# A planner's order of weight splits and chain parts on ScalarE and VectorE

## The chip, the cores and the metric

The kernel runs on one core of a Trainium2 chip. The time is device microseconds of one execution; the kernel before is given by the median of three runs.

## The reference, cut to what matters

Two blocks of a network run one after the other on 256 tokens of width 1024 in fp32: a block of two layers (a feed-forward net before and after a gMLP mixer, then the same around an MLA attention whose keys and values are computed once in between), and a block of one layer with two attentions in parallel and a gate on each.

```python
def swiglu(n, w_gate, w_up, w_down):
    return (silu(n @ w_gate) * (n @ w_up)) @ w_down        # 1024 -> 2816 -> 1024

# first block, layer 0 with the gMLP, layer 1 with the MLA
h = h + 0.5 * rms_norm(swiglu(rms_norm(h, g), ...), g_post)   # f0, f2
h = h + rms_norm(mixer(rms_norm(h, g)), g_post)
h = h + 0.5 * rms_norm(swiglu(rms_norm(h, g), ...), g_post)   # f1, f3
# after layer 0: k_nope, k_rope, v = shared_kv(h)

# second block
x = x + 0.5 * swiglu_ffn(x, ...)                              # f4
(fq, fk, fv, ff, dq, dk, dv, iq, ik, iw, ga, gb) = split_columns(rms_norm(x) @ w_in)
o_a = fox_attention(norm(fq), norm(fk), fv, log_sigmoid(ff + b))      # logits + cumulative sums of log f
o_b = dsa_attention(norm(dq), norm(dk), dv, iq, ik, iw, rel_bias)     # top 64 keys by an index score
x = x + (sigmoid(ga) * (o_a @ w_a) + sigmoid(gb) * (o_b @ w_b)) @ w_out
x = x + 0.5 * swiglu_ffn(x, ...)                              # f5
```

## The kernel before

**Tiling.** The 256 tokens are two blocks of 128 (b = 0 and 1). The weights, 283 MB in fp32, come from HBM in 525 units of mostly 128 x 1024 numbers, in one fixed order on SyncE's queue into a ring of 5 (w_raw, RAW). Every product is done in a split form: a unit is w_hi + w_lo, where w_hi is the unit rounded to the matmul's fp32r type, by a copy on ScalarE (split_hi, L1240), and w_lo is w_raw − w_hi, on VectorE (split_lo, L1467). The two lie in a ring of 10 (SPLIT). The activations are split alike (nT_hi, nT_lo), and TensorE does x_hi·w_hi, x_hi·w_lo and x_lo·w_hi (product3, L956 to L958). A unit of 1024 columns is six such matmuls for one block of tokens; most units are used first for block 0 and, some units later, for block 1.

**Chains.** What lies between two products is a chain of parts on several engines. At the end of a net, for each block: post (squares on ScalarE, a mean on VectorE, L1560, a root on GpSimd, the weighting in two halves, L1569 and L1571), h_add (two halves, L1580 and L1582), and then, for each half of the columns, the next net's norm transpose nT (four transposes on TensorE, L946; the gained step on VectorE, L1488; nT_hi on ScalarE, L1251; the lo step on VectorE, L1494), while measure works out the norm's own scale (L1513). Inside a net there are silu and hT. In the attentions there are att0 (scores on TensorE; mask, maximum and sums on VectorE, L1740 to L1752), att1 (exponential on ScalarE, scaling on VectorE, L1759, L1761), att2 (transposes, copied by VectorE, L1767), att3 (the product with the values and the output's transpose); head_square, head_norm and head_turn for the heads' norms (L1877, L1886, L1888); top and sel for the sparse attention's choice of keys (MAX8 and MATCH_REPLACE8, L1862, L1864, then L1870, L1872).

**What sets the order.** Each engine executes its instructions in the order of its program, and that order is settled when the kernel is built, by a planner in Python (class Plan). It has a clock for each engine and a table PARTS with an estimated time for each part. Plan.group (and fill, for a few products of the attentions) goes through TensorE's units one by one. For each it makes sure that the unit is split (need), advances TensorE's clock, and then calls two functions. turn looks at the active chains and puts into the programs the parts that may go: a part on ScalarE or VectorE may go when its input is there and the engine's clock is at most 4.0 us ahead of TensorE's (0.8 for chains marked low). pump puts splits into the programs: a w_lo when w_hi is done and VectorE's clock is at most 3.0 us ahead with fewer than 3 units split and not begun, else at most 0.8; in the same way a w_hi on ScalarE. pass_time advances TensorE's clock by 0.25 us where it has nothing to do, with a turn. wait_for repeats that, with a pump, until what a unit needs is there.

So turn goes first and pump second, and whatever turn has put into VectorE's program stands ahead of the next w_lo.

**The programs.** dve_program, act_program and the others go through the plan's steps in order and put out the instructions of each cue. The semaphores follow from that order. SyncE's list of loads depends on the units alone.

Of the kernel before, what the change touches and what calls it, by code (L numbers as in the profile page):

```python
# [12 lines left out]
ACT = mybir.ActivationFunctionType  # L13
# [96 lines left out]
def matmuls(columns, n):  # L110
    return n * (columns / 2400 + 0.014)
# [24 lines left out]
    "lf2": [("DVE", 0.3), ("ACT", 1.6)], "lf3": [("DVE", 0.3)],  # L136
    "index": ([("PE", 0.9), ("ACT", 0.6)], [("PE", 0.96), ("ACT", 1.05)]), "index_sum": ([("DVE", 1.4)], [("DVE", 1.9)]),
    "top": ([("DVE", 0.6)], [("DVE", 0.9)]), "sel": [("DVE", 0.7)], "cum": [("PE", 0.3), ("DVE", 0.15)],
    "cumT": [("PE", 0.15), ("DVE", 0.3)], "head_square": [("ACT", 0.69), ("DVE", 0.85), ("POOL", 1.5)],
    "head_norm": [("DVE", 1.4)], "head_turn": [("PE", 0.44), ("ACT", 0.6)], "fv": [("ACT", 0.69)], "gate": [("ACT", 1.4)],  # L140
    "branch": ([("DVE", 1.4)], [("DVE", 2.9)]), "mT": [("PE", 0.44), ("ACT", 0.55), ("DVE", 0.64)],
}
# [6 lines left out]
SPLIT_US = {"ACT": 1.05, "DVE": 1.24}  # L149
# [46 lines left out]
class Plan:  # L196
# [92 lines left out]
    def may_go(self, c, cue):  # L289

        now, (engine, us) = self.clock["PE"], self.parts(cue)[c.part][:2]
        if c.part == 0 and cue[0] in TAKES and not self.pair_free():
            return False
        if STAGED.get(cue[0]) == c.part:
            former = self.staged[len(self.stage_of) % 2]
            if former is not None and former not in self.done:
                return False
        if engine == "PE":
            if cue[0] in TURNS and any(self.turn_free[(self.n_turns + k) % 2] > now for k in range(self.turns(cue))):
                return False  # L300
            return c.ready + HOP <= now
        return c.ready <= max(self.clock[engine], now) + 0.5 and self.clock[engine] <= now + (0.8 if c.low else 4.0)

    def turn(self, b=None):
        for c in list(self.active):
# [62 lines left out]
    def pump(self):  # L368

        now = self.clock["PE"]  # L370
        for _ in range(4):
            if self.n_split < self.n_hi:
                ahead = 3.0 if self.n_split - self.n_begun < 3 else 0.8
                if self.hi_done[self.n_split] <= max(self.clock["DVE"], now) + 0.4 and self.clock["DVE"] <= now + ahead:
                    self.split_lo()
            if self.room() and self.raw_room():
                j = self.n_hi
                ahead = 3.0 if j - self.n_begun < 4 else 0.8
                ready = max(self.loaded(j), self.use_done.get(j - SPLIT, 0.0))
                if ready <= max(self.clock["ACT"], now) + 0.5 and self.clock["ACT"] <= now + ahead:  # L380
                    self.split_hi()
# [27 lines left out]
    def group(self, g):  # L409
        n = len(g.units)  # L410
        lag = n if g.lag is None else min(g.lag, n)
        order = g.order or []
        for i in range(0 if g.order else n + lag):
            if i < n:
                order.append((0, i))
            if i >= lag:
                order.append((1, i - lag))
        for b, i in order:
            if g.units[i] == min(g.last_unit(p[4]) for p in g.pieces[-1] + g.pieces[0]):
                self.finish(b)  # L420
            if i == 0:
                while not self.pair_free():
                    self.pass_time()
                self.take_pair((*g.name, b), g.emptied_by(b))
            self.wait_for(*{arrival(b, kt)[0] for kt, _, _, _, _, _, arrival in g.pieces[i]})
            self.step((g, b, i))
            self.need(g.units[i])
            us = sum(matmuls(width, 3) for _, _, _, width, _, _, _ in g.pieces[i])
            self.clock["PE"] = max(self.clock["PE"], self.split_done[g.units[i]]) + us
            if b == 1:  # L430
                self.used([(g.units[i], None)])
            if i == n - 1:
                self.chain(b, *g.chain(b))
            self.turn()
            self.pump()

# [47 lines left out]
def build(nc, d, out):  # L484
    ctx = ExitStack()
    with ctx:
# [144 lines left out]
        plan = Plan()  # L631
# [141 lines left out]
        def fill(units, cue, last=False):  # L773

            def work_():
                while cue[0] in TAKES and not plan.pair_free():
                    plan.pass_time()
                plan.step()
                for j, _ in units:
                    plan.need(j)  # L780
                plan.place(cue, plan.split_done[units[-1][0]])
                if last:
                    plan.used(units)
                plan.turn()
                plan.pump()
            return work_
# [1296 lines left out]
```

## Time and profile before

| | |
|---|---|
| median of 3 runs | 1651.86 us (1651.04, 1651.86, 1653.71) |
| the profiled execution | 1652.49 us |
| its span | 1650.7 us |
| mean granted clock of TensorE | 0.987 |
| busy: TensorE, VectorE, ScalarE, GpSimd | 97%, 59%, 47%, 5% |
| moved | 285 MB, 173 GB/s on the mean |

The span runs from the first to the last instruction. Where the profile says that an engine waits, it names the line whose end released it. A granted clock below 1 means that TensorE ran a part of that stretch at its lower level.

### The profile page before, as it was taken

What the parts mean: (1) busy time and instruction counts of PE and PEld (TensorE: products, weight loads), DVE (VectorE), ACT (ScalarE), POOL (GpSimd) and SP (SyncE); (2) the same over time, 40 slices, a digit from 0 to 9 for tenths busy, and PEclk for the clock granted to TensorE, in tenths of its full rate; (3) what the DMA queues carried; (4) which work ended last, traced back from release to release, by engine and by line L of the source; (5) the groups of instructions that cost most, each with busy time, mean ns of one, the idle gap of its engine ahead of it and who ended that gap; (6) DMA issues with size and microseconds to landing.
All of it is one profiled execution on the core that took longest, in us unless ns stands there. A gap on an engine that the chain in (4) does not pass through costs nothing.

```text
span 1650.7 us, 19832 instructions
## 1 busy us (share of the span) xinstructions
PE 1596.9 (97%) x7758; PEld 1314.5 (80%) x7758; DVE 965.9 (59%) x1247; ACT 777.0 (47%) x1021; POOL 76.9 (5%) x127
## 2 busy tenths in 40 slices
PE   7999979999999899999989999999999889999998
PEld 5888868888888788887868888888887667888887
DVE  6554567656563765536666563755447876665543
ACT  5444444455452544536545452644446435454431
POOL 2000011000000100001000000000002210000000
PEclk9999989999999899999999999999999989999999
DMA  7654546556564555544346564565455332655541
GB/s 253 210 187 169 185 156 215 203 168 206 177 204 147 166 174 183 198 160 147 121 140 206 185 197 158 175 201 191 166 184 147 116 114 83 226 178 190 179 169 74
DMA packets 129996, 285.16 MB, mean 173 GB/s; under 512 B 15522, under 2 KB 30112, under 8 KB 129904
## 3 DMA queue, kind: packets, MB, share of 16 engines
q1 hardware_dynamic: 126784, 275.37, 49.7%
q0 software_dynamic: 2640, 7.59, 1.7%
q8 instruction: 62, 1.02, 0.2%
q10 hardware_dynamic: 480, 0.93, 0.2%
q14 instruction: 30, 0.25, 0.0%
HBM read 282.78 MB, written 1.06 MB: 172 GB/s over the span
## 4 chain that ended last, share of the span: by engine, by line
PE 82%; issue 11%; DVE 4%; ACT 1%; DMA 1%; POOL 1%; SPq 0%; DVEq 0%; POOLq 0%; ACTq 0%
PE ps L956 25%; PE ps L958 25%; PE ps L957 25%; PE ps L946 4%; DVE w_lo L1467 1%; PE ps L1173 1%; DMA g_v<-in_gmlp_w_s 1%; PE ps L1026 0%; PE ps L1143 0%; PE ps L1139 0%; DMA w_raw<-in_ffn_w_up 0%; PE ps L1126 0%; POOL stat L2012 0%; DVE stat L1742 0%; PE ps L1136 0%
## 5 line engine op out<-in xcount | busy, mean ns | idle before, releaser
L1467 DVE TENSOR_TENSOR w_lo<-w_raw,w_hi 128x1024 fp32r<-128x1024 f32 (+2 forms) x525 | 630.4, 1217 | 428.3 <-ACT w_hi L1240 423.4
L1240 ACT ACTIVATE w_hi<-w_raw 128x1024 fp32r<-128x1024 f32 (+2 forms) x525 | 546.6, 1053 | 480.5 <-PE ps L958 454.0
L956 PE MATMUL ps<-w_hi,nT_hi 128*128 128x512 f32 (+2 forms) x1504 | 581.8, 387 | 19.3 <-DVE w_lo L1467 11.4
L958 PE MATMUL ps<-w_hi,nT_lo 128*128 128x512 f32 (+2 forms) x1504 | 569.1, 378 | 0.0
L957 PE MATMUL ps<-w_lo,nT_hi 128*128 128x512 f32 (+2 forms) x1504 | 568.1, 378 | 0.0
L956 PEld LDWEIGHTS ps<-w_hi,nT_hi 128*128 128x128 f32 x1504 | 287.1, 191 | 74.6 <-DVE w_lo L1467 15.9
L958 PEld LDWEIGHTS ps<-w_hi,nT_lo 128*128 128x128 f32 x1504 | 286.9, 191 | 53.0
L957 PEld LDWEIGHTS ps<-w_lo,nT_hi 128*128 128x128 f32 x1504 | 287.4, 191 | 47.7
L956 PE MATMUL ps<-w_hi,f_hT_hi 128*128 128x512 f32 x528 | 209.3, 396 | 0.0
L958 PE MATMUL ps<-w_hi,f_hT_lo 128*128 128x512 f32 x528 | 208.4, 395 | 0.0
L957 PE MATMUL ps<-w_lo,f_hT_hi 128*128 128x512 f32 x528 | 208.2, 394 | 0.0
L958 PEld LDWEIGHTS ps<-w_hi,f_hT_lo 128*128 128x128 f32 x528 | 99.0, 188 | 23.5
L957 PEld LDWEIGHTS ps<-w_lo,f_hT_hi 128*128 128x128 f32 x528 | 99.1, 188 | 23.0
L956 PEld LDWEIGHTS ps<-w_hi,f_hT_hi 128*128 128x128 f32 x528 | 99.0, 188 | 22.7
L1246 ACT ACTIVATE f_hT_hi<-ps 128x512 fp32r<-128x512 f32 (+1 forms) x72 | 40.5, 563 | 75.2 <-PE ps L946 75.2
L1274 ACT ACTIVATE f_th<-ps,stat 128x512 f32<-128x512 f32 (+1 forms) x72 | 47.1, 654 | 46.5 <-PE ps L958 46.4
L1475 DVE SCALAR_TENSOR_TENSOR f_hT_lo<-ps,f_hT_hi 128x512 fp32r<-128x512 f32 (+1 forms) x72 | 46.5, 646 | 36.0 <-ACT f_hT_hi L1246 34.7
L1551 DVE SCALAR_TENSOR_TENSOR f_th<-f_th,stat,ps 128x512 f32<-128x512 f32 (+1 forms) x72 | 50.3, 699 | 25.9 <-ACT f_th L1274 25.9
L1960 POOL TENSOR_TENSOR stat<-stat,half 128x1 f32<-128x1 f32 x20 | 15.8, 788 | 909.7 <-DVE stat L1560 849.1
L1251 ACT ACTIVATE nT_hi<-gained 128x512 fp32r<-128x512 f32 x40 | 25.2, 631 | 63.9 <-DVE gained L1488 63.5
L1488 DVE TENSOR_TENSOR gained<-ps,gcol 128x512 f32<-128x512 f32 (+1 forms) x44 | 29.7, 678 | 36.5 <-PE ps L946 34.5
L946 PE MATMUL ps<-cst,f_th 128*128 128x128 f32 x264 | 40.6, 272 | 0.4 <-DVE f_th L1551 0.4
(289 smaller groups left out, 1028.0 us busy)
## 6 DMA issues: line engine op xcount, KB each, us to landing
w_raw<-in_ffn_w_gate SPq DMA_DIRECT2D x264, 256.0 KB, 3.0
w_raw<-in_ffn_w_up SPq DMA_DIRECT2D x264, 256.0 KB, 3.5
w_raw<-in_ffn_w_down SPq DMA_DIRECT2D x132, 512.0 KB, 3.9
w_raw<-in_w_in SPq DMA_DIRECT2D x36, 512.0 KB, 3.6
w_raw<-in_gmlp_w_in SPq DMA_DIRECT2D x32, 512.0 KB, 4.9
w_raw<-in_gmlp_w_out SPq DMA_DIRECT2D x16, 512.0 KB, 4.5
w_raw<-in_mla_w_o SPq DMA_DIRECT2D x8, 512.0 KB, 4.1
w_raw<-in_w_out SPq DMA_DIRECT2D x8, 512.0 KB, 4.6
```

The costliest lines, as they stand in the source:

```text
L946: ins = e.transpose(bank(i, n * P, P)[0:t.shape[1], :], t, ident[0:t.shape[0], 0:t.shape[0]])
L956: e.matmul(dst, x[0], w[0], start=start, stop=False, skip_group_check=True)
L957: e.matmul(dst, x[0], w[1], start=False, stop=False, skip_group_check=True)
L958: return e.matmul(dst, x[1], w[0], start=False, stop=stop, skip_group_check=True)
L1240: e.activation(w_hi[:, j % SPLIT, 0:a * w], w_raw[:, j % RAW, 0:a * w], ACT.Copy).then_inc(hi_made.sem, hi_made.mark(j))
L1246: e.activation(dst[0][:, kt0:kt0 + n, cols(b)], src, ACT.Copy, scale=scale).then_inc(hi_out.sem, hi_out.mark(event))
L1251: e.activation(dst[0][:, kt0:kt0 + n, cols(b)], g, ACT.Copy).then_inc(hi_out.sem, hi_out.mark(event))
L1274: e.activation(th[f][:, b, 0:g.n], G, ACT.Silu, scale=r_(b)).then_inc(tanh_made.sem, tanh_made.mark(("silu", f, s, b)))
L1467: e.tensor_tensor(w_lo[:, j % SPLIT, 0:a * w], w_raw[:, j % RAW, 0:a * w], hi.bitcast(F32), ALU.subtract).then_inc(lo_made.sem, lo_made.ma ...
L1475: e.scalar_tensor_tensor(out=dst[1][:, kt0:kt0 + n, cols(b)], in0=src, scalar=scale, in1=dst[0][:, kt0:kt0 + n, cols(b)].bitcast(F32), op0 ...
L1488: e.tensor_tensor(g, src, gain, ALU.mult).then_inc(tbank.sem(event), 1)
L1551: e.scalar_tensor_tensor(out=th[f][:, b, 0:n], in0=th[f][:, b, 0:n], scalar=r_(b), in1=two[1][:, 0:n], op0=ALU.mult, op1=ALU.mult).then_in ...
```

## The change

In Plan.group and in fill, pump is called a first time ahead of turn when fewer than 3 units are split and not begun (split_ahead). In may_go the horizon for chain parts on ScalarE and VectorE is 1.6 us instead of 4.0 in that case; it stays 0.8 for low chains and has no bearing on GpSimd. In PARTS the root of head_square on GpSimd is entered with 2.9 us instead of 1.5.

```diff
@@ PARTS
-    "cumT": [("PE", 0.15), ("DVE", 0.3)], "head_square": [("ACT", 0.69), ("DVE", 0.85), ("POOL", 1.5)],
+    "cumT": [("PE", 0.15), ("DVE", 0.3)], "head_square": [("ACT", 0.69), ("DVE", 0.85), ("POOL", 2.9)],
@@ Plan.may_go
-        return c.ready <= max(self.clock[engine], now) + 0.5 and self.clock[engine] <= now + (0.8 if c.low else 4.0)
+        ahead = 0.8 if c.low else 4.0 if self.split_ahead() >= 3 or engine not in SPLIT_US else 1.6
+        return c.ready <= max(self.clock[engine], now) + 0.5 and self.clock[engine] <= now + ahead
+
+    def split_ahead(self):
+
+        return self.n_split - self.n_begun
@@ Plan.pump
-                ahead = 3.0 if self.n_split - self.n_begun < 3 else 0.8
+                ahead = 3.0 if self.split_ahead() < 3 else 0.8
@@ Plan.group
                 self.chain(b, *g.chain(b))
+            if self.split_ahead() < 3:
+                self.pump()
             self.turn()
             self.pump()
@@ fill
                 if last:
                     plan.used(units)
+                if plan.split_ahead() < 3:
+                    plan.pump()
                 plan.turn()
                 plan.pump()
```

No instruction is added or taken away but one load of a ScalarE function table. Rows move on PE, DVE, ACT and POOL. Line numbers in the changed file are 9 higher in the engines' programs (L1467 is L1476, L1488 is L1497, L1494 is L1503, L1740 is L1749). Three places on VectorE, whose splits TensorE waits for:

The start of the run, from the lo step of the first norm's transposes; x2 or x3 counts equal rows in succession, ang and turn are the angles of the rotary table, gcol the gain columns. The first row shown of the split (L1467) is w_lo.4, the last w_lo.5:

```order
L1494 TENSOR_TENSOR nT_lo<-gained,nT_hi 128x4x128 x2
L1467 TENSOR_TENSOR w_lo<-w_raw,w_hi 128x1024
L1513 TENSOR_SCALAR stat<-stat 128x1 x2
L1500 COPY gcol<-ps 128x70
L1517 CAST pos<-pos_i 128x2
L1522 TENSOR_SCALAR ang<-invf,pos 128x32
L1524 TENSOR_SCALAR turn<-ang 128x32
L1526 TENSOR_SCALAR turn<-turn 128x32
L1533 SCALAR_TENSOR_TENSOR ang<-turn,ang 128x32 x3
L1536 TENSOR_SCALAR ang<-ang 128x32
L1538 TENSOR_SCALAR ang<-ang 128x32
L1467 TENSOR_TENSOR w_lo<-w_raw,w_hi 128x1024
```

In the changed kernel, from w_lo.2:

```order
L1476 TENSOR_TENSOR w_lo<-w_raw,w_hi 128x1024
L1503 TENSOR_TENSOR nT_lo<-gained,nT_hi 128x4x128 x2
L1476 TENSOR_TENSOR w_lo<-w_raw,w_hi 128x1024
L1522 TENSOR_SCALAR stat<-stat 128x1
L1476 TENSOR_TENSOR w_lo<-w_raw,w_hi 128x1024
L1497 TENSOR_TENSOR gained<-ps,gcol 128x512
L1476 TENSOR_TENSOR w_lo<-w_raw,w_hi 128x1024
L1503 TENSOR_TENSOR nT_lo<-gained,nT_hi 128x4x128
L1476 TENSOR_TENSOR w_lo<-w_raw,w_hi 128x1024
L1522 TENSOR_SCALAR stat<-stat 128x1
L1509 COPY gcol<-ps 128x70
```

What moved: four w_lo (.3 to .6) stand ahead of gcol, pos and the angles, where before two (.3, .4) did and .5 stood behind the first run of angles.

The entry of f1, whose norm's transposes (gained, nT_lo) and post and h_add (ps, h) of the net's predecessor, the gMLP, fall among the last units of the gMLP's output product. Before, from w_lo.118 to w_lo.121:

```order
L1467 TENSOR_TENSOR w_lo<-w_raw,w_hi 128x1024
L1488 TENSOR_TENSOR gained<-ps,gcol 128x512
L1467 TENSOR_TENSOR w_lo<-w_raw,w_hi 128x1024 x2
L1494 TENSOR_TENSOR nT_lo<-gained,nT_hi 128x4x128
L1560 TENSOR_SCALAR stat<-stat 128x1
L1569 SCALAR_TENSOR_TENSOR ps<-ps,post_g 128x512
L1571 SCALAR_TENSOR_TENSOR ps<-ps,post_g 128x512
L1580 SCALAR_TENSOR_TENSOR h<-ps,stat,h 128x512
L1582 SCALAR_TENSOR_TENSOR h<-ps,stat,h 128x512
L1513 TENSOR_SCALAR stat<-stat 128x1
L1467 TENSOR_TENSOR w_lo<-w_raw,w_hi 128x1024
```

In the changed kernel, from the row behind w_lo.117:

```order
L1497 TENSOR_TENSOR gained<-ps,gcol 128x512
L1503 TENSOR_TENSOR nT_lo<-gained,nT_hi 128x4x128
L1497 TENSOR_TENSOR gained<-ps,gcol 128x512
L1569 TENSOR_SCALAR stat<-stat 128x1
L1503 TENSOR_TENSOR nT_lo<-gained,nT_hi 128x4x128
L1578 SCALAR_TENSOR_TENSOR ps<-ps,post_g 128x512
L1580 SCALAR_TENSOR_TENSOR ps<-ps,post_g 128x512
L1589 SCALAR_TENSOR_TENSOR h<-ps,stat,h 128x512
L1591 SCALAR_TENSOR_TENSOR h<-ps,stat,h 128x512
L1476 TENSOR_TENSOR w_lo<-w_raw,w_hi 128x1024 x4
L1522 TENSOR_SCALAR stat<-stat 128x1
```

What moved: w_lo.118 to .121 stand together behind the whole chain of block 1, where before .118 to .120 stood inside it.

The second mixer, inside the attentions; x_sel and x_top are the sparse attention's choice, x_p the probabilities, x_oa the output of the first attention, work with x_hg a head norm. Before, from w_lo.430 to w_lo.431:

```order
L1467 TENSOR_TENSOR w_lo<-w_raw,w_hi 128x1024
L1862 MAX x_top<-x_sel 128x8
L1864 MATCH_REPLACE x_sel<-x_top,x_sel 128x256
L1870 TENSOR_SCALAR x_sel<-x_sel 128x256
L1872 TENSOR_TENSOR x_sel<-x_sel,cst 128x256
L1759 RECIPROCAL stat<-stat 128x4
L1761 TENSOR_TENSOR x_p<-x_p,stat 128x1024
L1767 COPY x_p<-ps 128x512
L1886 TENSOR_TENSOR work<-ps,stat 128x512
L1888 TENSOR_TENSOR work<-work,x_hg 128x512
L1467 TENSOR_TENSOR w_lo<-w_raw,w_hi 128x1024
```

In the changed kernel, from the row ahead of w_lo.430 to the two behind .431:

```order
L1484 SCALAR_TENSOR_TENSOR x_oa_lo<-ps,x_oa_hi 128x2x128
L1476 TENSOR_TENSOR w_lo<-w_raw,w_hi 128x1024
L1895 TENSOR_TENSOR work<-ps,stat 128x512
L1897 TENSOR_TENSOR work<-work,x_hg 128x512
L1476 TENSOR_TENSOR w_lo<-w_raw,w_hi 128x1024
L1749 TENSOR_TENSOR x_p<-ps,cst 128x1024
L1751 TENSOR_REDUCE stat<-x_p 128x4
L1753 TENSOR_SCALAR stat<-stat 128x4
L1759 TENSOR_TENSOR stat<-stat,x_cum 128x4
L1761 TENSOR_TENSOR stat<-x_cum,stat 128x4
L1776 COPY x_p<-ps 128x512
L1476 TENSOR_TENSOR w_lo<-w_raw,w_hi 128x1024 x2
```

What moved: between w_lo.430 and .431 the choice of keys and the parts x_p are gone and two rows of a head norm are left; the next attention part stands behind .431 and ahead of .432.

## Rows read from the trace of the kernel before

**Rows 1.** The page, part 1: busy time, share of the span, instructions, by engine.
```profile
PE 1596.9 (97%) x7758; PEld 1314.5 (80%) x7758; DVE 965.9 (59%) x1247; ACT 777.0 (47%) x1021; POOL 76.9 (5%) x127
```

**Rows 2.** What TensorE waits for: total us, times, longest.
```profile
PE ps L956 <- DVE w_lo L1467: 12.0, 8, 4.0
PE ps L946 <- DMA g_v<-in_gmlp_w_s: 9.3, 1, 9.3
PE ps L956 <- DVE nT_lo L1494: 6.7, 5, 2.3
...
PE ps L956 <- ACT m_kT L1333: 1.5, 1, 1.5
```

**Rows 3.** Windows: stretch, length, busy by engine (instructions), granted clock, DMA share, GB/s.
```profile
11.00:25.40 14.40, 10.99 (x39) 8.06 (x40) 12.56 (x29) 12.23 (x16) 1.93 (x6) 1.00 0.75 261
25.40:28.90 3.50, 3.50 (x10) 2.51 (x9) 3.19 (x13) 1.56 (x2) 0.00 (x0) 0.51 0.48 150
351.00:380.00 29.00, 29.00 (x136) 23.70 (x135) 20.04 (x28) 16.46 (x25) 2.96 (x5) 1.00 0.43 132
545.00:587.00 42.00, 35.76 (x172) 30.12 (x171) 30.71 (x58) 21.54 (x35) 6.55 (x11) 0.88 0.41 131
753.00:791.00 38.00, 35.87 (x198) 30.33 (x197) 30.05 (x50) 25.50 (x43) 4.70 (x11) 1.00 0.47 158
1041.00:1069.00 28.00, 28.00 (x133) 22.96 (x133) 22.20 (x31) 17.95 (x27) 3.90 (x8) 1.00 0.53 169
1256.00:1294.00 38.00, 32.83 (x178) 24.91 (x178) 28.98 (x88) 22.16 (x34) 8.17 (x7) 1.00 0.28 97
1294.00:1335.00 41.00, 39.45 (x212) 29.22 (x210) 31.68 (x66) 22.65 (x46) 5.49 (x4) 1.00 0.40 129
1335.00:1360.00 25.00, 19.56 (x95) 14.18 (x93) 17.39 (x28) 5.94 (x14) 2.74 (x2) 0.80 0.31 103
```

**Rows 4.** VectorE's groups of instructions: count | busy, mean ns | idle before.
```profile
L1467 DVE TENSOR_TENSOR w_lo<-w_raw,w_hi 128x1024 fp32r<-128x1024 f32 x512 | 617.9, 1223 | 425.1 <-ACT w_hi L1240 420.2
...
L1488 DVE TENSOR_TENSOR gained<-ps,gcol 128x512 f32<-128x512 f32 x42 | 28.8, 690 | 35.2 <-PE ps L946 34.5 <-issue 0.7
L1494 DVE TENSOR_TENSOR nT_lo<-gained,nT_hi 128x512 fp32r<-128x512 f32 x40 | 27.4, 687 | 5.9 <-ACT nT_hi L1251 5.6
L1580 DVE SCALAR_TENSOR_TENSOR h<-ps,stat,h 128x512 f32<-128x512 f32 x12 | 9.0, 751 | 1.4
...
L1569 DVE SCALAR_TENSOR_TENSOR ps<-ps,post_g 128x512 f32<-128x512 f32 x12 | 8.3, 690 | 0.0
```

**Rows 5.** Timeline of TensorE: start, length, line, operation [idle before <-releaser].
```profile
24.48 0.50 PE L956 MATMUL ps<-w_hi,nT_hi 128*128 128x512 f32 x1 [2.04 <-DVE w_lo L1467]
...
1337.12 0.63 PE L956 MATMUL ps<-w_hi,nT_hi 128*128 128x512 f32 x1
1337.54 0.63 PE L957 MATMUL ps<-w_lo,nT_hi 128*128 128x512 f32 x1
...
1341.17 0.50 PE L956 MATMUL ps<-w_hi,nT_hi 128*128 128x512 f32 x1 [1.37 <-DVE w_lo L1467]
1341.51 0.39 PE L957 MATMUL ps<-w_lo,nT_hi 128*128 128x512 f32 x1
1341.74 0.40 PE L958 MATMUL ps<-w_hi,nT_lo 128*128 128x512 f32 x1
...
1347.22 0.79 PE L956 MATMUL ps<-w_hi,nT_hi 128*128 128x512 f32 x1 [3.96 <-DVE w_lo L1467]
```

**Rows 6.** Timeline of VectorE at the entry of f1.
```profile
362.35 1.22 DVE L1467 TENSOR_TENSOR w_lo<-w_raw,w_hi 128x1024 fp32r<-128x1024 f32 x1
...
365.19 2.35 DVE L1467 TENSOR_TENSOR w_lo<-w_raw,w_hi 128x1024 fp32r<-128x1024 f32 x2
```

**Rows 7.** Timeline of VectorE near the end of the second mixer.
```profile
1339.90 1.22 DVE L1467 TENSOR_TENSOR w_lo<-w_raw,w_hi 128x1024 fp32r<-128x1024 f32 x1
...
1345.95 1.22 DVE L1467 TENSOR_TENSOR w_lo<-w_raw,w_hi 128x1024 fp32r<-128x1024 f32 x1
```

## The prediction

> **What bounds the kernel now.** I read the page first: TensorE is busy for 97% of the span, VectorE for 59%, ScalarE for 47% [rows 1]. The span is therefore TensorE's own work plus what it idles, 1650.7 − 1596.9 = 53.8 us, of which 4.4 lie after its last instruction. The change alters no instruction's size and adds none, it only moves rows on PE, DVE, ACT and POOL. So it can change three things: TensorE's idle time, the time that TensorE spends at the low granted clock, and that tail. The list of what TensorE waits for says whom it waits for [rows 2]: 12.0 us, in 8 waits, for w_lo, VectorE's half of a weight split; 6.7 us for the last step of a norm's transpose (nT_lo), and single waits for attention steps. The longest wait for a transfer, 9.3 us for g_v, is no matter of VectorE's order.
>
> VectorE idles for 41% and yet is what TensorE waits for: a matter of order within a few microseconds, not of the amount of work. The windows show where [rows 3]. In the entry of a feed-forward net in the middle of the run (351 to 380, 1041 to 1069) TensorE has no idle time at all. At the start (11 to 25.4) 3.4 us of 14.4 are idle, at the entry of the shared keys and values (545 to 587) 6.2 of 42, at the MLA entry (753 to 791) 2.1, and in the second mixer (1256 to 1360) 5.2 + 1.55 + 5.4 = 12.2 us, with 1.37 and 3.96 in its two last waits for w_lo [rows 5]. In the 3.5 us behind the start, in the keys and values and at the mixer's end the granted clock is below 1, down to 0.51, the lower of its two levels, 1.2 of 2.4 GHz [rows 3]. Rows of TensorE at both levels show the price: matmuls of one kind stand 0.23 us apart at the higher level and 0.43 at the lower [rows 5], so half of what runs at the lower level is lost.
>
> **The prices** are the means of VectorE's rows [rows 4]: w_lo 1.22 us, the gained and the lo step of a norm transpose 0.69 each, post in two halves of 0.69 and h_add in two of 0.75. TensorE takes 6 × 0.23 = 1.38 us for a unit [rows 5]. VectorE is thus 0.16 us faster than TensorE per unit and catches up slowly: whatever is put ahead of a w_lo is given back over eight units for one w_lo.
>
> **Part 1, a split goes ahead of the chains when under three are in stock.** *Start.* TensorE is idle for 3.4 us of 14.4, the last 2.04 before unit 5 for its w_lo [rows 5], and then runs for 3.5 us at 0.51 of the clock [rows 3]. On VectorE the steps of the second half's transposes stand ahead of w_lo.3 and .4, and the gain columns and a run of angle arithmetic ahead of w_lo.5, with two more runs ahead of .6; in the new order w_lo.4 to .6 have one step of 0.69 at most between them and the angles come behind. I leave 1.15 us of the idle (the second half's transposes now come a little late) and give the low clock back: −3.4 + 1.15 − 3.5/2 = **−4.0** (if the low stretch stays: −2.2; if no wait is left: −5.1). *Entry of the gMLP:* the transposes go behind the last down unit and the load of g_v's weights is issued about half a unit earlier, in front of the 9.3 us wait: **−0.5** (0 to −1).
>
> *Entry of f1 (units 111 to 123).* Here nothing waits now. VectorE's rows alternate splits with the chain of the second token block: one w_lo at 362.35, two more at 365.19 behind the gained step, then the lo step, post and h_add [rows 6]. In the new order the chain stands together: gained, lo, gained, mean, lo, post, h_add and only then four w_lo in a row. The reason is the plan's own count: at that point more than three are in stock, and the block then empties the stock in one go. Counted from the end of unit 113 on TensorE, VectorE must do the last gained (0.36 us of transposes ahead of it), 0.63 of ScalarE in between, lo, post, h_add and w_lo.118: 0.36 + 0.69 + about as much on ScalarE + 0.69 + 1.38 + 1.50 + 1.22 = 6.5 us. TensorE reaches unit 118 after four units, 4 × 1.38 = 5.5. So it waits about 1.0 us. Five w_lo and two transposes later it waits again, about 0.8: **+1.8** (0 to +3). *Entry of f4* (1041 to 1069) has the same two lists: **+1.8** (0 to +3). *Entry of f3:* no row moves that anyone waits for: 0. *Shared keys and values:* the same bunching, but its transposes now come earlier, and part of the waits for nT_lo [rows 2] goes: **−0.9** (−2 to +1).
>
> *MLA entry (units 251 to 263).* The 2.1 us of now, 1.5 for m_kT [rows 2] and the rest for a w_lo, go. New ones: the norm's transpose of the second block about 0.45; unit 254, whose w_lo is now behind post and h_add, 1.2; the small query steps 0.35 and 0.5; the first rotary query product, which stands behind five w_lo instead of three, about 2.5. Together 5.0 − 2.1 = **+2.9** (0 to +4.5).
>
> **Part 2, chain parts keep to 1.6 us when under three are in stock.** This and part 1 act together in the second mixer. Its longest waits are a queue on VectorE, not a lack of it: between the w_lo that begins at 1339.90 and the next, at 1345.95, VectorE has ten rows without idle and does the top-k (MAX8, MATCH_REPLACE8), softmax and gate steps of branches whose results nobody on TensorE needs yet, and TensorE stands for 3.96 us [rows 5, 7]. In the new order w_lo.430 and .431 have two steps of 0.7 us between them (L1895, L1897), the last top-k rounds go behind w_lo.436, and no run of attention steps of over 3 us stands ahead of a w_lo in need. What goes: 12.2 us of idle, and the low clock of 1335 to 1360, 0.80 on the mean: 0.20 × 25 = 5.0 us, less 0.4 for the idle within it = 4.6. What comes, walked in the new order with the durations of now: the cumulative sums for the forget gate wait 1.3 (lf3 is later), the turn of the first fox keys 2.0 (its norm now stands behind two sums), that of fox queries 0.8, of the sparse queries 0.9, small ones 0.4, in all 5.4; and one stretch at the low clock of the kind seen now, 1.5. Net −16.8 + 6.9 = **−10** (−15 where only small waits replace them, 0 where every removed microsecond comes back on att2 or head_turn).
>
> A word of the Trainium skill on this: "TensorE: Matmul & The Clock Gate", section "HAM oscillation — how this bites in real kernels", says that a gap lets the clock fall and that the stretch after it loses half its length. The pace of 0.43 against 0.23 agrees with the half. But here the fall at 1336 has no long idle gap before it, only a stretch of small matmuls; by the page alone the 1.6 us there would not be given back by fewer gaps, and the stage would come to −8.4.
>
> **Part 3, head_square at 2.9 on GpSimd.** It only makes the plan believe that head norms come later: two pairs of POOL's rows change places, and head norms go behind other work. Its price is in the 2.0 us above. One table load of ScalarE is saved at the start and lies in its slack (47% busy): 0. SyncE's list of loads is the same.
>
> **Sum.** −4.0 − 0.5 + 1.8 − 0.9 + 2.9 + 0 + 1.8 − 10 = **−8.9**. The profiled execution took 1652.5 (span 1650.7 plus 1.8 around it), so 1643.6; the median of the runs is 0.6 lower, which gives **1643.0**.
>
> **The rivals.** *(a) The bunching costs more than the mixer gains.* Whether chains put together starve TensorE is decided at four entries that are gapless or nearly so. At their upper ends they cost 3 + 3 + 4.5 + 1 = 11.5. Against them stand −2.2 and −0.5 at the start and, if attention gains only half, −5: +3.8, 1655.6. It decides from a mixer gain of under 7 us with upper ends everywhere. For it: a packed chain of lo, post, h_add is 3.6 us of VectorE, in which TensorE uses up 2.6 units of stock. Against: the upper ends need all four together. *(b) The wait only passes on in the mixer.* VectorE is busy 29.0 + 31.7 + 17.4 = 78 of 104 us from 1256 to 1360, TensorE 92 [rows 3]; if head_turn and att2 wait for what w_lo no longer waits for, the mixer gives nothing: −8.9 + 10 = +1, 1653, no change. Against: the parts moved back (top-k, sparse softmax) stand in the new order behind the whole first branch. *(c) The new waits bring low clock of their own.* Now the clock falls in stretches that hold gaps of 2 us and more [rows 3, 5]; the new order has three such gaps (MLA entry, fox keys, keys and values), 1.7 us each: about +4.5, 1647.5. *(d) The plan's order changes but VectorE is late all the same*, because a w_lo that is placed early waits for its w_hi: then the start and the mixer give half each, 1650. "TensorE: Matmul & The Clock Gate" in the Trainium skill (section "Architectural detail: the array is 16× 32×32, not 1× 128×128") says that ScalarE and VectorE are strictly first in, first out; by it a w_lo that waits holds the chains behind it. The mixer has no such wait now: both w_lo begin without idle ahead of them [rows 7].
>
> **How the numbers follow.** Chances: forecast 0.58 (own range 1637 to 1648), (c) 0.15, (d) 0.07, (b) 0.11, (a) 0.09. Measurement can tell about 0.2%, 3.3 us. Faster than 1648.6: 0.57 of the forecast, 0.12 of (c), 0.02 of (d) = 0.71. Within: 0.01 + 0.03 + 0.05 + 0.08 + 0.01 = 0.18. Slower than 1655.2: 0.03 of (b) and 0.08 of (a) = 0.11. The range of 8 in 10 leaves out (a), most of (b), and what lies under the forecast's lower end: 1636 to 1651.5.
>
> **What would show it.** Right: no TensorE wait for w_lo over 1 us between 11 and 30 us; the clock near 1 from 25 to 29; TensorE idle of 5 to 7 us in the second mixer instead of 12.2, on the cumulative sums and head turns; new waits of about 1 us for w_lo at units 118 and 343 and for the MLA entry 5 us in all. Wrong: entries without new waits (the walk is too harsh, the time is nearer 1637), or waits of 3 us and more on head_turn and att2 (b).

## The result and the profile after

| | before | changed |
|---|---|---|
| median (4 runs each) | 1651.99 us | 1635.2 us (1634.05 to 1637.3) |
| ratio, 95% interval | | 0.9899 (0.9881 to 0.9916) |
| the profiled execution, its span | 1652.49, 1650.7 us | 1637.30, 1635.5 us |
| the same kernel in a later comparison | 1652.92 us | 1633.53 us, ratio 0.9883 (0.9868 to 0.9897) |

The changed kernel is 16.8 us faster; 9 were forecast, and 1635.2 lies 0.8 us under the range. The profiled execution is the slowest of its four. The page's head and its busy times:

```profile
span 1635.5 us, 19831 instructions
...
PE 1592.9 (97%) x7758; PEld 1311.4 (80%) x7758; DVE 967.6 (59%) x1247; ACT 772.9 (47%) x1020; POOL 84.1 (5%) x127
```

TensorE is busy for 4.0 us less than in [rows 1]: its instructions are the same, so that is time at the low clock that is gone. The other 11.2 of the span's 15.2 us are idle time. What TensorE waits for (total us, times, longest):

```profile
PE ps L965 <- DVE nT_lo L1503: 9.0, 7, 4.1
...
PE ps L955 <- DMA g_v<-in_gmlp_w_s: 5.3, 1, 5.3
PE ps L965 <- DVE w_lo L1476: 5.1, 7, 1.9
...
PE ps L955 <- DVE work L1897: 2.3, 2, 1.5
```

Against [rows 2], w_lo falls from 12.0 to 5.1 us. But the wait for g_v's load falls from 9.3 to 5.3, which by the prediction no order on VectorE should change, and nT_lo grows from 6.7 to 9.0. The windows (stretch, length, busy by engine, granted clock, DMA share, GB/s), to be read beside [rows 3]; the same work stands 3 to 15 us earlier, so that the bounds of the stretches differ:

```profile
11.00:25.40 14.40, 12.57 (x47) 9.39 (x48) 12.45 (x22) 11.16 (x15) 2.29 (x6) 1.00 0.92 307
25.40:28.90 3.50, 3.50 (x17) 2.91 (x16) 3.35 (x8) 1.46 (x2) 0.63 (x2) 1.00 0.93 287
347.00:378.00 31.00, 29.62 (x137) 23.56 (x136) 23.29 (x31) 19.25 (x28) 4.66 (x5) 1.00 0.43 143
538.00:580.00 42.00, 36.84 (x183) 31.25 (x182) 31.69 (x53) 23.15 (x40) 6.52 (x11) 0.92 0.44 138
747.00:787.00 40.00, 36.02 (x195) 29.62 (x194) 31.77 (x50) 23.71 (x39) 6.99 (x10) 1.00 0.52 170
1037.00:1067.00 30.00, 28.96 (x135) 23.06 (x134) 23.97 (x32) 17.61 (x26) 4.82 (x6) 1.00 0.52 173
1252.00:1290.00 38.00, 35.90 (x198) 28.48 (x196) 30.80 (x90) 24.03 (x36) 9.54 (x9) 1.00 0.36 119
1290.00:1331.00 41.00, 40.13 (x209) 29.51 (x208) 30.46 (x54) 19.69 (x43) 4.75 (x6) 0.94 0.40 124
1331.00:1356.00 25.00, 25.00 (x137) 19.91 (x136) 21.05 (x44) 14.54 (x30) 0.00 (x0) 0.96 0.42 135
```

The start idles 1.8 us instead of 3.4 and keeps its clock. The f1 and f4 entries, gapless before, idle 1.4 and 1.0 us; the keys and values 5.2 instead of 6.2; the MLA entry 4.0 in 40 us; the second mixer 2.1 + 0.9 + 0 instead of 12.2.

Where a given unit of weights ends on TensorE tells what each place is worth. The units are the same in all kernels, so the difference between two traces at the end of unit 65, 106, 172, 242, 332, 404 and at the span's end splits the whole. For example unit 65 ends at 207.5 us before and 203.8 after: the start gives −3.7. Each row of the table is one trace.

| us, profiled runs against the kernel before | start | gMLP entry | f1 | keys, values | MLA | f4 | 2nd mixer | span |
|---|---|---|---|---|---|---|---|---|
| forecast | −4.0 | −0.5 | +1.8 | −0.9 | +2.9 | +1.8 | −10 | −8.9 |
| changed | −3.7 | −3.3 | +1.6 | −2.3 | +2.5 | +1.8 | −11.7 | −15.2 |
| changed, second trace | −4.7 | −4.6 | +1.6 | −2.8 | +3.6 | +1.6 | −14.9 | −20.2 |
| pump first only | −2.6 | −3.9 | +1.6 | −2.3 | +1.8 | +1.8 | −12.4 | −16.1 |
| horizon only | −0.8 | +0.4 | 0.0 | −0.1 | +0.8 | 0.0 | −9.2 | −8.9 |
| mixer only | +0.1 | −0.4 | −0.2 | 0.0 | 0.0 | 0.0 | −13.2 | −13.7 |
| weight loads held | +1.7 | −3.5 | −0.2 | −0.1 | +0.1 | 0.0 | −0.7 | −2.7 |
| splits ahead of the turn | −4.0 | −3.9 | +1.7 | −2.4 | +4.0 | +1.8 | −14.8 | −17.6 |
| entries as before | −4.0 | −4.5 | 0.0 | −2.4 | +0.7 | 0.0 | −11.6 | −21.9 |
| root as before | −4.1 | −2.9 | +1.6 | −2.4 | +2.7 | +1.6 | −12.5 | −16.0 |
| gMLP entry as before | −3.1 | +0.3 | +1.6 | −2.2 | +2.4 | +1.6 | −11.7 | −11.0 |
| pump first under 5 | −2.9 | −0.1 | +0.1 | −4.2 | +7.0 | −0.1 | −12.1 | −12.4 |
| both under 5 | −3.9 | −0.2 | −0.2 | −4.2 | +3.7 | −0.1 | −12.3 | −17.1 |
| by place | −4.3 | −3.8 | −0.2 | −4.0 | 0.0 | 0.0 | −11.7 | −24.0 |

The start scatters by more than a microsecond with one order (+1.7 in a kernel whose order there is before's): it holds the first loads. Elsewhere, places where the order is before's are within 0.4 us of zero, except where the clock fell in one trace and not in the other: −0.7 in the mixer of the held loads, and +0.7 at the MLA of the entries as before, where the granted clock of 50 us behind the entry is 0.93 and before 0.97. Two traces of the changed kernel differ by 1.3 us at the gMLP, 1.1 at the MLA and 3.2 in the mixer.

### The profile page after: what moved, and what is told of

Its sections match the earlier page's. It is cut to its first block, busy times and chain, and to the rows that moved or that the text cites. A ratio compares the mean times of both kernels' runs of the same rounds, so it can differ in the third digit from the quotient of the medians.

```text
span 1635.5 us, 19831 instructions
## 1 busy us (share of the span) xinstructions
PE 1592.9 (97%) x7758; PEld 1311.4 (80%) x7758; DVE 967.6 (59%) x1247; ACT 772.9 (47%) x1020; POOL 84.1 (5%) x127
## 4 chain that ended last, share of the span: by engine, by line
PE 81%; issue 11%; DVE 4%; ACT 2%; DMA 1%; POOL 1%; SPq 0%; DVEq 0%; POOLq 0%; ACTq 0%
PE ps L965 25%; PE ps L967 25%; PE ps L966 25%; PE ps L955 4%; DVE w_lo L1476 1%; PE ps L1182 1%; DMA w_raw<-in_ffn_w_up 1%; PE ps L1035 0%; PE ps L1148 0%; PE ps L1152 0%; DMA g_v<-in_gmlp_w_s 0%; DVE nT_lo L1503 0%; PE ps L1135 0%; ACT work L1294 0%; POOL stat L1962 0%
## 5 line engine op out<-in xcount | busy, mean ns | idle before, releaser
L1476 DVE TENSOR_TENSOR w_lo<-w_raw,w_hi 128x1024 fp32r<-128x1024 f32 (+2 forms) x525 | 630.4, 1217 | 434.3 <-ACT w_hi L1249 428.5
L1497 DVE TENSOR_TENSOR gained<-ps,gcol 128x512 f32<-128x512 f32 (+1 forms) x44 | 29.6, 677 | 29.9 <-PE ps L955 28.2
```

The costliest lines, as they stand in the source:

```text
L1476: e.tensor_tensor(w_lo[:, j % SPLIT, 0:a * w], w_raw[:, j % RAW, 0:a * w], hi.bitcast(F32), ALU.subtract).then_inc(lo_made.sem, lo_made.ma ...
L1497: e.tensor_tensor(g, src, gain, ALU.mult).then_inc(tbank.sem(event), 1)
```

## The experiments

**The changed kernel again.** No edit.

> The changed kernel once more, for a second trace. Theory A: the load of g_v's weights is short (6.8 us from issue to landing, wait of 5.3 us) because VectorE's order keeps w_lo.70 to .73 behind the first turn of g_v, so that the ring of raw weights stays full and SyncE issues only two loads in that stretch instead of five. Then it is short again, 6.5 to 7.2 us, and the time is 1634 to 1637. Rival B: the load's length is chance; then it lies anywhere from 6.8 to 10.3 us and the time with it, up to 1639.

1633.53 us (1632.3 to 1635.4); TensorE waits 5.3 us for g_v again and the load took 6.8 us. That speaks against rival B; the kernels below with this order at the place bear it out (6.6 to 7.1 us). The mixer differs: −14.9 instead of −11.7 with the same order. The windows of this trace over the same stretch of the mixer show why:

```profile
1250.00:1288.00 38.00, 35.91 (x198) 28.61 (x197) 30.77 (x91) 24.05 (x36) 9.56 (x9) 1.00 0.37 120
1288.00:1329.00 41.00, 40.13 (x220) 29.65 (x220) 32.04 (x56) 21.23 (x45) 4.90 (x6) 1.00 0.40 129
1329.00:1354.00 25.00, 25.00 (x143) 19.41 (x142) 21.86 (x49) 14.27 (x32) 0.00 (x0) 1.00 0.40 127
```

Busy and idle are those of the first trace (2.1 + 0.9 + 0 idle), but the clock is 1.00 where the first trace has 0.94 and 0.96. At the same place in both, the score products of the first attention end and a transpose follows, without idle time ahead; in the first trace:

```profile
1304.26 1.13 PE L1148 MATMUL ps<-x_ncumT,cst 8*128 8x256 f32 x4
1305.32 0.79 PE L955 MATMUL ps<-cst,x_p 128*128 128x128 f32 x4
1305.76 0.78 PE L965 MATMUL ps<-w_hi,nT_hi 128*128 128x512 f32 x1
1306.33 0.63 PE L966 MATMUL ps<-w_lo,nT_hi 128*128 128x512 f32 x1
1306.76 0.63 PE L967 MATMUL ps<-w_hi,nT_lo 128*128 128x512 f32 x1
```

and in the second:

```profile
1302.40 1.13 PE L1148 MATMUL ps<-x_ncumT,cst 8*128 8x256 f32 x4
1303.45 0.65 PE L955 MATMUL ps<-cst,x_p 128*128 128x128 f32 x4
1303.86 0.48 PE L965 MATMUL ps<-w_hi,nT_hi 128*128 128x512 f32 x1
1304.18 0.40 PE L966 MATMUL ps<-w_lo,nT_hi 128*128 128x512 f32 x1
1304.41 0.40 PE L967 MATMUL ps<-w_hi,nT_lo 128*128 128x512 f32 x1
```

Then matmuls of one kind stand 0.43 us apart in the first and 0.23 in the second. Two such stretches are what the first trace has more of in the mixer, 3.2 us. One order gives both, so the order alone doesn't decide them, and they are a good part of the 5 us by which runs of the changed kernel scatter.

**The parts alone.**

```diff
# pump first only: horizon and root as before
-        ahead = 0.8 if c.low else 4.0 if self.split_ahead() >= 3 or engine not in SPLIT_US else 1.6
+        ahead = 0.8 if c.low else 4.0
# horizon only: pump after turn, root as before
-            if self.split_ahead() < 3:
-                self.pump()
```

> Only the first call of pump ahead of turn; horizon 4.0 and the root at 1.5 as before. VectorE's order is then that of the changed kernel at the entry of the gMLP, in the keys and values, nearly so at f1 and f4, and differs at the start, the MLA entry and in the second half of the second mixer. Theory A: g_v's load is short again (6.8 us, -3.5), keys and values -2.4, f1 and f4 +1.8 each, MLA +2; the start -2 and the mixer -5 of its -11: about 1644. Rival C (the shorter horizon does it all): no gain in the mixer, 1650 or above.

1636.94 us, ratio 0.9901 (0.9887 to 0.9916): the forecast of 1644 was far off. The mixer gave all of its gain, −12.4, not −5.

> Only the shorter horizon of 1.6 us; pump after turn, the root at 1.5. VectorE's order moves at the start, a little at the MLA entry and from unit 412 in the second mixer; the entries of gMLP, f1, f4 and the keys and values stay as before. Theory A: g_v's load stays at about 10.3 us, no new waits at f1 and f4; the start -3 and the mixer -6: about 1643. Rival C (pump first does it all): 1650 or above.

1644.51 us, ratio 0.9949 (0.9932 to 0.9966), 1.5 us above what was expected, but all of it in the mixer (−9.2); the start gave −0.8 instead of −3. In 104 us of the mixer TensorE idles 12.2 us before, 3.0 in the changed kernel, 2.9 with pump first alone and 7.4 with the horizon alone. Of the 8.2 us of waits for w_lo there, pump first alone leaves none and the horizon alone 1.0, with new waits for other steps. So both parts take away the same waits, and they do not add up there: −12.4 and −9.2 make −11.7 to −14.9. Of the horizon's −9.2 us, 4.8 are idle time; the granted clock of the 104 us is 0.98 with it and 0.95 before. Pump first brings nearly everything else: start, gMLP, keys and values, and the losses at the three entries. The shorter horizon on top of it is worth 3.4 us in the medians of one comparison (1636.94 to 1633.53), but 1.7 against the first four runs of the changed kernel; 1 to 2 lie at the start, which scatters as much, and the rest can't be placed within the scatter of the mixer's clock. Rival C fell in both forms.

```diff
# root as before
-"head_square": [("ACT", 0.69), ("DVE", 0.85), ("POOL", 2.9)]
+"head_square": [("ACT", 0.69), ("DVE", 0.85), ("POOL", 1.5)]
```

> The changed kernel with head_square's root entered at 1.5 as before; the order differs only between units 421 and 451 of the mixer. If the entry of 2.9 matters, the two waits for head norms there (1.5 and 0.8 us) become longer, by 2 to 4 us: 1637 to 1639. If it does not matter: 1635.

1634.62 us, ratio 0.9881 (0.9865 to 0.9898): the entry of 2.9 us makes no difference that shows. By itself, without the two other parts, it wasn't tried.

**Do the places add up?** The rules from unit 405 on only, and then the rules off at three entries only:

```diff
# mixer only
-        ahead = 0.8 if c.low else 4.0 if self.split_ahead() >= 3 or engine not in SPLIT_US else 1.6
+        ahead = 0.8 if c.low else 4.0 if self.n_begun < 405 or self.split_ahead() >= 3 or engine not in SPLIT_US else 1.6
...
-            if self.split_ahead() < 3:
+            if self.n_begun >= 405 and self.split_ahead() < 3:
# entries as before: near() is false for units 105 to 127, 244 to 289, 335 to 353
-        ahead = 0.8 if c.low else 4.0 if self.split_ahead() >= 3 or engine not in SPLIT_US else 1.6
+        ahead = 0.8 if c.low else 4.0 if self.split_ahead() >= 3 or not self.near() or engine not in SPLIT_US else 1.6
...
-            if self.split_ahead() < 3:
+            if self.near() and self.split_ahead() < 3:
```

> All three parts, but the first two only from unit 405 on, so that VectorE's order is before's up to there and the changed kernel's from there. Theory A (places add up): the second mixer alone gives -11.3, about 1640.6, with idle time in the mixer of 3 us instead of 12; g_v's load 10.3 us. Rival D (the mixer's gain hangs on the phase with which the weight loads come in from the places ahead): the gain differs from -11 by more than 2 us.

1639.63 us, ratio 0.9918 (0.9903 to 0.9933), g_v's wait 9.0 us. The mixer gave −13.2, between the two traces of the changed kernel (−11.7 and −14.9): within the scatter of the clock it doesn't depend on what lies ahead.

> The changed kernel with both rules off at units 105 to 127, 244 to 289 and 335 to 353: VectorE's order there is before's (f1, MLA, f4), elsewhere the changed kernel's. Theory A (places add up): the entries give back 2.1 + 2.8 + 1.8 = 6.7 us, time 1628 to 1629. Rival D (what is saved comes back as other waits, or the entries' losses come from elsewhere): above 1632.

1630.68 us, ratio 0.9859 (0.9845 to 0.9874), faster than the changed kernel, and 1.7 us above the upper end of what adding up gave. f1 and f4 lose nothing now, and the MLA 0.7, which is the clock named above: with the same order there the last kernel below loses nothing. So the losses at the entries come from the new order there. How, VectorE's rows of the changed kernel show for f1 (the lo step, post, h_add and then four w_lo in one group):

```profile
359.00 0.69 DVE L1497 TENSOR_TENSOR gained<-ps,gcol 128x512 f32<-128x512 f32 x1 [0.94 <-PE ps L955]
...
360.39 0.69 DVE L1503 TENSOR_TENSOR nT_lo<-gained,nT_hi 128x512 fp32r<-128x512 f32 x1 [0.31 <-ACT nT_hi L1260]
361.00 0.69 DVE L1578 SCALAR_TENSOR_TENSOR ps<-ps,post_g 128x512 f32<-128x512 f32 x1
361.60 0.69 DVE L1580 SCALAR_TENSOR_TENSOR ps<-ps,post_g 128x512 f32<-128x512 f32 x1
362.40 0.75 DVE L1589 SCALAR_TENSOR_TENSOR h<-ps,stat,h 128x512 f32<-128x512 f32 x1
363.07 0.74 DVE L1591 SCALAR_TENSOR_TENSOR h<-ps,stat,h 128x512 f32<-128x512 f32 x1
363.73 4.62 DVE L1476 TENSOR_TENSOR w_lo<-w_raw,w_hi 128x1024 fp32r<-128x1024 f32 x4
```

and TensorE's two waits that follow:

```profile
365.00 0.50 PE L965 MATMUL ps<-w_hi,nT_hi 128*128 128x512 f32 x1 [0.55 <-DVE w_lo L1476]
...
372.02 0.47 PE L965 MATMUL ps<-w_hi,nT_hi 128*128 128x512 f32 x1 [0.39 <-DVE nT_lo L1503]
```

The four w_lo follow one another from 363.73; the first of them, unit 118's, ends near 364.9, and TensorE begins unit 118 at 365.00 after 0.55 us of idle. In [rows 6] the two w_lo of 365.19 stand ahead of post and h_add. For f4 TensorE's waits are the same two (0.55 and 0.38 us); for the MLA the rows aren't shown here.

**Why g_v's load got short.** In the kernel before, three weight loads come in beside g_v's 1024 KB, which are issued at 207.83 us and have landed at 218.16: one issued at 205.21, two at 208.03 and 209.16 (a fourth, earlier one lands 0.3 us behind g_v's issue). The load takes 10.3 us (DMA issues of 204 to 218.2 us: count, KB each, us from issue to landing):

```profile
w_raw<-in_gmlp_w_in SPq DMA_DIRECT2D x3, 512.0 KB, 4.4
g_v<-in_gmlp_w_s POOLq DMA_DIRECT2D x1, 1024.0 KB, 10.3
```

In the changed kernel none does (202 to 211 us):

```profile
g_v<-in_gmlp_w_s POOLq DMA_DIRECT2D x1, 1024.0 KB, 6.8
```

SyncE issues a load when a raw buffer is free, and it is free when the w_lo of the unit in it is done. VectorE's timeline of the changed kernel says why none is: between the lo step of the transposes and the first turn of g_v there is no w_lo at all, and the next one follows the turn.

```profile
205.71 0.69 DVE L1503 TENSOR_TENSOR nT_lo<-gained,nT_hi 128x512 fp32r<-128x512 f32 x1 [0.31 <-ACT nT_hi L1260]
...
208.39 0.74 DVE L1591 SCALAR_TENSOR_TENSOR h<-ps,stat,h 128x512 f32<-128x512 f32 x1
212.18 0.69 DVE L1610 TENSOR_TENSOR g_wsT<-ps,cst 128x512 f32<-128x512 f32 x1 [3.05 <-PE ps L955]
212.79 2.35 DVE L1476 TENSOR_TENSOR w_lo<-w_raw,w_hi 128x1024 fp32r<-128x1024 f32 x2
```

The test on the kernel before, where no other row moves:

```diff
# weight loads held (SyncE's program of the kernel before)
                 if j >= RAW:
                     e.wait_ge(lo_made.sem, lo_made.after(j - RAW))
+                if j == 75:
+                    e.wait_ge(ws_in.sem, ws_in.after("ws"))
```

> The kernel before with one wait more: SyncE holds the load of unit 75 and all behind it until g_v's weights have landed. VectorE's order is untouched. Theory A (the weight loads take bandwidth from g_v's load): its load goes from 10.3 to about 7 us, the wait from 9.3 to 6, the time to about 1648.5. Rival B (chance, or the load's length set by its own descriptors): 10 us still, 1652.

1649.61 us, ratio 0.9976 (0.9966 to 0.9986): 4.1 us faster, with VectorE's order untouched. The load alone:

```profile
g_v<-in_gmlp_w_s POOLq DMA_DIRECT2D x1, 1024.0 KB, 6.7
```

That VectorE's own work beside the load makes it slow is out too: while it comes in, VectorE is busy for 2.03 us in the kernel before and for 2.03 here, and for 4.21 in the changed kernel, whose load is short.

> The changed kernel, but w_lo.70 to .73 stand ahead of the first turn of g_v on VectorE, so that raw buffers come free and SyncE issues weight loads beside g_v's. Theory A: g_v's load is 9 to 10.5 us again, the time 1638 to 1639. Rival B: 6.8 us, 1635 as the changed kernel.

```diff
# splits ahead of the turn (Plan.may_go of the changed kernel)
+        if cue[0] == "ws_turn" and engine == "DVE" and self.n_split < 74:
+            return False
```

1636.34 us, ratio 0.9896 (0.9881 to 0.991), and the load took 6.6 us: the forecast failed. The edit missed its aim. The four w_lo did stand ahead of the turn, but still behind the transposes, post and h_add, so that the first weight load was issued at 209.97 us, 0.5 us before g_v's weights had landed. It isn't the turn, then, that keeps the loads back, but all of the chain of the gMLP's entry. So the entry as a whole was put back:

```diff
# gMLP entry as before: near() as above, false for units 55 to 74
+        return not 55 <= self.n_begun < 75
```

> The changed kernel with both rules off from unit 55 to 74, so that VectorE's order at the entry of the gMLP is before's (w_lo.70 to .72 ahead of the norm's last transpose) and the changed kernel's elsewhere. Theory A (g_v's load is slow where weight loads run beside it): SyncE issues units 75 to 77 from 2.6 us ahead of g_v's load to 1.3 us behind it, the load takes 10 us again, and the place gives back 3.5: 1637 to 1638. Rival B (what shortens the load is the earlier start of the whole stretch): 6.8 us and 1634.

1640.33 us, ratio 0.9922 (0.9907 to 0.9937), 12.3 us under the kernel before of the same comparison. The changed kernel was 16.8 and 19.4 under it, so 4.5 to 7.1 us are lost where about 3.5 were expected. In the trace the place's gain is gone (+0.3, so 3.6 to 4.9 of the loss are there); the rest lies at the start and in the mixer, within what these scatter with one order. The load is slow beside weight loads again (202 to 215.3 us):

```profile
g_v<-in_gmlp_w_s POOLq DMA_DIRECT2D x1, 1024.0 KB, 10.4
...
w_raw<-in_gmlp_w_in SPq DMA_DIRECT2D x3, 512.0 KB, 6.2
```

**A bound of 5 instead of 3.**

> The changed kernel with pump called first when under 5 (not 3) units are in stock; the horizon's bound stays at 3. At f1 w_lo.118 to .120 then stand between the transposes' steps instead of behind post and h_add. If the losses at f1, f4 and MLA come from chain parts put ahead of splits while the stock is 3 to 5, they go, -1.7 -1.7 -2: about 1629 to 1630, as with the entries left as before. If splits put earlier only push the chains back, the waits come on nT_lo instead: 1634 or above.

> Both rules with the bound at 5 instead of 3. The entries as in the run with pump first under 5, but chain parts keep to 1.6 us most of the time; in the mixer heads' norms and score parts then come later. If the mixer is bound by splits: 1629. If chain parts are what is late there by now (waits for a head norm of 1.5 and 0.8 us are left): 1633 to 1637.

```diff
# pump first under 5; both under 5 has the horizon's 3 at 5 too
-            if self.split_ahead() < 3:
+            if self.split_ahead() < 5:
```

1639.48 us, ratio 0.9921 (0.9906 to 0.9936), and 1637.63 us, 0.9911 (0.9894 to 0.9927): both above the hoped 1629 to 1630, the second also 0.6 us above its other range. f1 and f4 lose nothing and the keys and values gain 4.2, as splits stand between the chains there. But the gMLP's gain is gone, for two reasons. Two weight loads are still coming in beside g_v's, which takes 8.5 and 8.9 us. And TensorE goes into the wait earlier, because the last four transposes of the norm and the gMLP's first unit (1.4 us) now stand behind it, so that it waits 8.8 and 9.3 us. The second kernel's rows of 201 to 213 us:

```profile
g_v<-in_gmlp_w_s POOLq DMA_DIRECT2D x1, 1024.0 KB, 8.9
...
w_raw<-in_gmlp_w_in SPq DMA_DIRECT2D x2, 512.0 KB, 5.9
```

And at the MLA the chains come late, behind splits: in the first of the two, TensorE waits for the rotary queries and the query's lo step.

```profile
785.92 0.74 PE L955 MATMUL ps<-cst,m_nat 128*128 128x128 f32 x4 [0.82 <-DVE m_nat L1717]
789.72 0.58 PE L965 MATMUL ps<-w_hi,m_ql_hi 128*128 128x256 f32 x1 [3.05 <-DVE m_ql_lo L1503]
```

**By place.** The bound is 5 at the keys and values, 0 at f1, MLA and f4, 3 elsewhere.

```diff
+    def enough(self):
+        if 170 <= self.n_begun < 232:
+            return 5
+        return 0 if any(a <= self.n_begun < b for a, b in ((105, 128), (244, 290), (335, 354))) else 3
...
-            if self.split_ahead() < 3:
+            if self.split_ahead() < self.enough():
```

> The changed kernel with the bound of both rules set by place: 5 units in stock at the shared keys and values (units 170 to 231, VectorE's order of the run with both under 5), 0 (before's order) at f1, MLA and f4 as in the run with the entries as before, 3 elsewhere (g_v, start, mixer as in the changed kernel). Places add up: -3.5 start, -0.5, -4 g_v, -4.3 keys and values, +0.7 MLA, -12 to -15 mixer = -23.6 to -26.6, so 1626 to 1629, with 1.9 us less at the keys and values than the run with the entries as before. If places do not add up, it is at 1631 or above.

1628.65 us (1628.33 to 1629.08), ratio 0.9856 (0.984 to 0.9873): the fastest here, 24.5 us under the kernel before; the entries as before were 23.0 under theirs, and the ratios don't tell the two apart. Every place came within a microsecond of what it was to give. Its waits:

```profile
PE ps L960 <- DMA g_v<-in_gmlp_w_s: 5.3, 1, 5.3
PE ps L970 <- DVE nT_lo L1508: 4.2, 4, 2.3
...
PE ps L970 <- DVE w_lo L1481: 1.9, 4, 0.7
```

w_lo, 12.0 us before, is 1.9. What is left are mostly loads and steps of norms and attentions.

## Why the prediction was wrong

The direction and, but for one place, the mechanism were right, and four of seven terms within 0.4 us of the first trace: start −4.0 against −3.7, f1 +1.8 against +1.6, MLA +2.9 against +2.5, f4 +1.8 against +1.8. The mixer is 1.7 off there. Some of that closeness is luck. The two traces are the slowest and the fastest of the changed kernel's eight runs, and in the second the start, the MLA and the mixer are 0.7, 0.7 and 4.9 off; the median lies 7.8 us under the forecast. At f1 the two waits are 0.55 and 0.39 us where 1.0 and 0.8 were walked, and a third of 0.45 (for f_th, at 374.1) wasn't in the walk.

- **The step that failed is the gMLP's entry.** It gave −0.5 for a load issued earlier; the place gave −3.3 and −4.6 (the wait is 4.0 us shorter in both traces; what they differ by is the clock, granted 0.89 and 0.94 in 30 us around the wait). The load isn't issued any earlier: 0.3 us after unit 65 in both kernels (207.83 after 207.53, 204.15 after 203.85). It is shorter, 6.8 us instead of 10.3. I had set the wait of 9.3 us [rows 2] apart as "no matter of VectorE's order"; but the weight loads beside it are, through the raw ring that w_lo empties. Two kernels show it, one in each direction: with the weight loads held g_v's took 6.7 us, with the entry as before 10.4. The Trainium skill says in "DMA: Bandwidth & Descriptors", section "Rules for kernel authors", that transfers issued from different engines run on the same 16 DMA engines and interleave. The rows agree: 6.6 to 7.1 us in the eight kernels where no weight load comes in beside it for more than 0.5 us, 8.5 and 8.9 beside two weight loads, 10.0 to 10.4 in the four kernels with three.
- **The mixer's term was short**: −10 against −11.7 and −14.9. The idle time was to fall by 12.2 − 5.4 = 6.8 us; it fell by 9.2 in both traces, to 3.0. Of what was to come, the cumulative sums wait 0.6 us (1.3 said), the turn of the fox keys 1.5 (2.0), that of the sparse queries 0.8 (0.9; ScalarE copies it to x_dqT at 1323.82 us, behind the wait that ends at 1323.07) and that of the fox queries 0.1 (0.8). The clock was to give 4.6 − 1.5 = 3.1; the traces leave 2.5 and 5.7 for it. Nor are such waits new. The sum took all 12.2 us away and then put waits back that the kernel before has too (1256 to 1360 us):

```profile
PE ps L956 <- DVE w_lo L1467: 8.2, 4, 4.0
PE ps L946 <- DVE work L1888: 2.0, 2, 1.1
PE ps L956 <- DVE work L1886: 1.1, 1, 1.1
PE ps L1200 <- DVE x_lf L1830: 0.7, 1, 0.7
```

- **Keys and values**: −0.9 against −2.3 and −2.8. The longest wait left there is 4.1 us for nT_lo. The idle time falls by 1.1 us (6.24 to 5.16), and I put the rest down to the clock: low for 0.16 × 42 = 6.7 us of that stretch instead of 0.24 × 42 = 10.
- **What I said would show it right** came in kind, and smaller: no wait for w_lo over 0.6 us at the start, new waits at units 118 and 343 for w_lo (0.55 us each, where 1 was said), mixer idle of 3 us (5 to 7 was said). The MLA entry idles 4.0 us, not 5.
- **The rivals.** (a): the bunching is real, but it costs 6 to 7 us against 21 to 27 gained elsewhere. (Its own terms, 11.5 − 2.7, let it decide below a mixer gain of 8.8, not 7.) (b): the waits did not pass on: the 8.2 us for w_lo are gone, and the waits for the other steps fell too, from 3.8 to 3.0. (c): the new waits bring no more clock loss than the old ones had: TensorE's busy time fell by 4.0 us in the first trace and 8.4 in the second. (Three stretches of 1.7 are 5.1, not 4.5.) (d): the start and the mixer did not give half but −3.7 and −11.7 or more.
- The clock: at 1336 in the kernel before I read that it falls behind small matmuls without an idle gap. The changed kernel shows the same at 1305.76, with no wait of TensorE over 0.1 us since 1273.6, and the second trace shows the same rows without a fall. So a gap is not needed for it, and the order alone does not settle it. The Trainium skill's "TensorE: Matmul & The Clock Gate", section "HAM oscillation — how this bites in real kernels", tells of a fall behind a gap; these rows show another case.

Left open: what decides between the two traces of the mixer whether the clock falls; and what part of the start's gain is order and what the scatter of the first loads.

## What to carry to other kernels

A wait for a big transfer isn't apart from the order of the engines: ask what else is on the DMA engines while it runs, and which engine's order lets those transfers go. When a rule of a scheduler is judged, split its effect by place with landmarks that all variants share; here one rule gains in four places and loses in three, and the places add up, so that a bound by place beats the rule. Do not take parts of a change to add up inside one place: two that take away the same wait do not.

## What the runs showed of the hardware

A load of 1024 KB from GpSimd's queue took 6.6 to 7.1 us with no other load beside it for more than 0.5 us, 8.5 and 8.9 beside two loads of 512 KB, 10.0 to 10.4 beside three. TensorE's clock fell to the lower level in the midst of work with no wait over 0.1 us, at 1305.76 us of one trace, and not in another with the same rows in the same order; two such stretches were worth 3.2 us.
